# Reordered loads, batched rotary copies and one more step of lag in an eight-core encoder block

### What does this kernel compute?

```python
a = rms_norm(h, g_mix)
qa, ka, va, qd, kd, vd, gate_na, gate_dil = split(a @ w_in)      # 8 + 12 heads of 64
y_na  = neighborhood_attention(qa, ka, va, rpb)                   # 8x16 window of a 64-wide grid, bias per head
y_dil = dilated_attention(rotary(qd, pos), rotary(kd, pos), vd)   # dilations 1, 4, 16, merged by denominators
mixed = sigmoid(gate_na) * (y_na @ W_A) + sigmoid(gate_dil) * (y_dil @ W_B)
h += mixed @ W_o
h += relu(rms_norm(h) @ W_up)**2 @ W_down
h += sigmoid(rms_norm(h) @ W_g) * (p @ W_p)
return rms_norm(h)
# rotary(x): x1, x2 = halves of a head; [x1*cos - x2*sin, x2*cos + x1*sin]
```

### What does the change do?

NLAG, DLAG and VLAG each grow by one, and the rings for q, k and v by one, one and two buffers. The first x tiles are issued ahead of the constants; dmask, wv and wqk[1] are issued later. The values are loaded one step earlier from step 10 on. Stores of aT come every third step in place of every step, the conversions every third step in place of every second (and in the dilated stage every third in place of every fourth), and the two halves of a bias table in two steps. cos and sin are stored four times in DRAM, so that one DMA loads them for a step in place of four. The copies of dilation 1 are issued after steps 3 and 7 of a unit, 8 copies of 128 KB each time.

```diff
--- before.py
+++ after.py
@@ -25,9 +25,9 @@
...
 LAG = 3
-NLAG = 3
-DLAG = 10
-VLAG = 8
+NLAG = 4
+DLAG = 11
+VLAG = 9
 N_LOADS = 24
...
@@ -261,7 +261,7 @@
...
     v_d = nc.dram_tensor("v_keep", [4, NG, 128, 768], BF16).ap()
-    cs_d = nc.dram_tensor("cs_keep", [2, 32, SEQ], F32).ap()
+    cs_d = nc.dram_tensor("cs_keep", [NG, 4, 32, 2, 512], F32).ap()
     order = slot_order()
...
@@ -300,9 +300,9 @@
...
                 wqk = [sb(phn, f"wqk{i}", [128, 8, 256], BF16) for i in range(2)]
-                qT = [sb(phn, f"qT{i}", [128, 512], BF16) for i in range(4)]
-                kT = [sb(phn, f"kT{i}", [128, 4, 128], BF16) for i in range(5)]
-                vv = [sb(phn, f"vv{i}", [128, 4, 192], BF16) for i in range(4)]
+                qT = [sb(phn, f"qT{i}", [128, 512], BF16) for i in range(5)]
+                kT = [sb(phn, f"kT{i}", [128, 4, 128], BF16) for i in range(6)]
+                vv = [sb(phn, f"vv{i}", [128, 4, 192], BF16) for i in range(6)]
                 bz = [sb(phn, f"bz{i}", [128, 2, 480], F32) for i in range(2)]
...
@@ -404,10 +406,6 @@
...
             w = Waiter(e, at)
-            e.dma_start(out=identb[:], in_=identb_d[:, :]).then_inc(const_in.up(by=16), 16)
-            e.dma_start(out=cst[:], in_=cst_d[:, :]).then_inc(const_in.up(by=16), 16)
-            e.dma_start(out=gmix[:], in_=grows_d[0:1, :].partition_broadcast(128)).then_inc(const_in.up(by=16), 16)
-            e.dma_start(out=dmask[:], in_=dmask_d[:, :]).then_inc(const_in.up(("const",), by=16), 16)
 
...
@@ -430,23 +428,22 @@
...
                 w.wait_ge("cso", half, tab)
-                dst = cs_d[tab].rearrange("f (q h j) -> q h f j", q=4, h=2)
                 for q in range(4):
-                    e.dma_start(out=dst[q, half], in_=cst_out[2 * half + tab][32 * q:32 * q + 32, :]).then_inc(
+                    src = cst_out[2 * half + tab][32 * q:32 * q + 32, :].unsqueeze(1).broadcast_to([32, 4, 512])
+                    e.dma_start(out=cs_d[2 * q + half, :, :, tab, :].rearrange("r f j -> f r j"), in_=src).then_inc(
                         cso_out.up(("cs_kept",), by=16), 16)
 
-            def load_bias(p):
+            def load_bias(p, hi):
                 if p >= 2:
-                    for hi in range(2):
-                        w.wait_ge("biased", 32 * (p - 2) + 31, hi)
+                    for k in range(2):
+                        w.wait_ge("biased", 32 * (p - 2) + 31, k)
                 if p == 1:
...
                         w.wait_ge("free", "an", NT - 1 - j)
-                for hi in range(2):
-                    e.dma_start(out=bias[p % 2][:, hi], in_=rpbx_d[2 * p + hi].rearrange("p (i c) -> p i c", i=4)).then_inc(
-                        bias_in[p % 2].up(("bias", p), by=16), 16)
+                e.dma_start(out=bias[p % 2][:, hi], in_=rpbx_d[2 * p + hi].rearrange("p (i c) -> p i c", i=4)).then_inc(
+                    bias_in[p % 2].up(("bias", p), by=16), 16)
 
...
@@ -477,16 +474,11 @@
...
                     w.wait_ge("cs_kept")
-                    for r in range(4):
-                        e.dma_start(out=cs[i][32 * r:32 * r + 32, :, :], in_=cs_d[:, :, 512 * n:512 * n + 512].rearrange("a f t -> f a t")).then_inc(
-                            cs_in[i].up(("cs", dc), by=16), 16)
-
-            def arrange(u, cols, key):
-                if key[1] >= 24 and key[1] % 8 >= 3:
-                    w.wait_ge("qkd", key[1] - 3)
-                j = key[1] % 3
-                if key[1] >= 8:
-                    w.wait_ge("arranged", u - 1)
+                    e.dma_start(out=cs[i][:, :, :], in_=cs_d[n].rearrange("r f a t -> (r f) a t")).then_inc(cs_in[i].up(("cs", dc), by=16), 16)
+
+            def arrange(u, part, cols):
+                j = 2 * (u % 2) + part
+                w.wait_ge("arranged", u - 1)
                 w.wait_ge("na_end")
...
@@ -496,43 +488,50 @@
...
                                         in_=AB[64 * k + 32 * hi:64 * k + 32 * hi + 32, half, cols]).then_inc(
-                                qkd_in[j].up(key, ("arranged", u), by=16), 16)
+                                qkd_in[j].up(("qkd", u, part), ("arranged", u), by=16), 16)
 
...
                 w.wait_ge("rot", dc, 1)
-                if g == 0:
-                    arrange(u, slice(512 * n, 512 * n + 512), ("qkd", dc))
+                if g == 0 and n in (3, 7):
+                    arrange(u, n // 4, slice(2048 * (n // 4), 2048 * (n // 4) + 2048))
                 elif n == 7:
-                    arrange(u, slice(0, SEQ), ("qkd", dc))
-
-            for t in range(3):
-                load_norm_x(t)
-            for t in range(3, 7):
+                    arrange(u, 0, slice(0, SEQ))
+
+            load_norm_x(0)
+            e.dma_start(out=gmix[:], in_=grows_d[0:1, :].partition_broadcast(128)).then_inc(gmix_in.up(("gmix",), by=16), 16)
+            load_norm_x(1)
+            e.dma_start(out=identb[:], in_=identb_d[:, :]).then_inc(const_in.up(by=16), 16)
+            e.dma_start(out=cst[:], in_=cst_d[:, :]).then_inc(const_in.up(("const",), by=16), 16)
+            for t in range(2, 7):
                 load_norm_x(t)
             for m in range(N_NA + NLAG + 1):
-                if 2 <= m <= N_NA + 1:
+                if 2 <= m < 10:
                     load_v(m - 2)
+                if m == 10:
+                    load_v(8)
+                if 10 <= m <= N_NA:
+                    load_v(m - 1)
                 if m < 7:
...
                         load_norm_x(4 * (m + 1) + j + 3)
-                if m == 0:
-                    load_bias(0)
+                if m < 2:
+                    load_bias(0, m)
+                if m == 3:
+                    e.dma_start(out=dmask[:], in_=dmask_d[:, :]).then_inc(dmask_in.up(("dmask",), by=16), 16)
                 if 1 <= m < 9:
                     keep_v(m - 1)
-                if m == 8:
-                    load_bias(1)
-                if 8 <= m < 16:
-                    keep_aT(m - 8)
+                if m in (8, 9):
+                    load_bias(1, m - 8)
+                if 8 <= m < 32 and m % 3 == 2:
+                    keep_aT((m - 8) // 3)
                 if m in (9, 11):
                     load_pos((m - 9) // 2)
-                if m == 16:
-                    for half in range(2):
-                        for tab in range(2):
-                            keep_cs(half, tab)
-                if m in (12, 20):
-                    load_bias(m // 8 + 1)
+                if 16 <= m < 20:
+                    keep_cs((m - 16) // 2, m % 2)
+                if m in (12, 14, 20, 22):
+                    load_bias(m // 8 + 1, m % 4 // 2)
                 if m >= NLAG + 2:
...
@@ -606,8 +605,8 @@
...
             e.dma_start(out=wqk[0][:], in_=wN_d[0].rearrange("p (k n) -> p k n", k=8)).then_inc(wqk_in[0].up(("wqk", 0), by=16), 16)
-            e.dma_start(out=wv[:], in_=wNV_d.rearrange("p (k n) -> p k n", k=8)).then_inc(wv_in.up(("wv",), by=16), 16)
-            e.dma_start(out=wqk[1][:], in_=wN_d[1].rearrange("p (k n) -> p k n", k=8)).then_inc(wqk_in[1].up(("wqk", 1), by=16), 16)
+            for i in range(2):
+                e.memset(vst[i][:, :, :, 64:128], 1.0).then_inc(pool_done.up(("vst_ones", i)), 1)
 
...
@@ -663,8 +662,7 @@
...
                     if u and DIL_ORDER[(u - 1) % 3] == 0:
-                        w.wait_ge("qkd", dc - 2)
-                        w.wait_ge("qkd", dc - 3)
+                        w.wait_ge("qkd", u - 1, 0)
                 for half in range(2):
...
@@ -695,8 +693,8 @@
...
                 norm_rstd(t)
-            for i in range(2):
-                e.memset(vst[i][:], 1.0).then_inc(pool_done.up(("vst_ones", i)), 1)
+                if t == 1:
+                    e.dma_start(out=wv[:], in_=wNV_d.rearrange("p (k n) -> p k n", k=8)).then_inc(wv_in.up(("wv",), by=16), 16)
             for m in range(N_NA + NLAG + 1):
...
@@ -706,12 +704,14 @@
...
                         scale_y(("na", c), [osb[hi][osr[hi].held("na", c)] for hi in range(2)])
+                if m == 2:
+                    e.dma_start(out=wqk[1][:], in_=wN_d[1].rearrange("p (k n) -> p k n", k=8)).then_inc(wqk_in[1].up(("wqk", 1), by=16), 16)
                 if m in (8, 16):
...
                         wqk_in[(m // 8 + 1) % 2].up(("wqk", m // 8 + 1), by=16), 16)
-                if 8 <= m < 32 and m % 2 == 1:
-                    convert((m - 9) // 2)
+                if 10 <= m < 32 and m % 3 == 1:
+                    convert((m - 10) // 3)
                 if m == 29:
...
@@ -730,10 +730,8 @@
...
                         load_wdv(dc // 8)
-                    if dc % 4 == 3:
-                        convert(11 + dc // 4)
-                if dc == N_DIL:
-                    convert(23)
+                if 5 <= dc <= 50 and dc % 3 == 2:
+                    convert(8 + (dc - 5) // 3)
                 if dc >= DLAG + 2 and unit(dc - DLAG - 2)[2] == 0:
...
@@ -913,11 +911,9 @@
...
                 bk = [banks[SC + sc.take(w, "dil", x, hi)] for hi in range(2)]
```

(22 more changed lines are left out.)

### What does the profiler show before the change?

How to read it: one execution, slowest core, us unless ns; L and a number is a source line. 1 busy time by engine, 2 the same in 40 slices (tenths; PEclk the granted TensorE clock), 3 DMA queues, 4 the chain that set the end, 5 groups by cost and what they waited for, 6 DMA issues and landing times.

```text
span 2517.3 us, 37861 instructions; the slowest of 8 cores (2478.8 to 2517.3 us)
## 1 busy us (share of the span) xinstructions
PE 2150.1 (85%) x12808; PEld 1078.7 (43%) x13040; DVE 1059.0 (42%) x1462; ACT 895.7 (36%) x1424; POOL 635.5 (25%) x681
## 2 busy tenths in 40 slices
PE   2785579567786772999999999999999999999797
PEld 1442344234454451444444444444444444444343
DVE  3564567554595451331431531531431432432322
ACT  2564568304353442231430430431431431422312
POOL 3451224343254322210410410400400401401203
PEclk9998889789998985999999999999999999999898
DMA  6537876566665646644374364364374373364250
GB/s 161 190 110 178 204 165 101 115 123 124 131 124 122 127 84 157 261 168 151 118 251 151 122 237 159 119 234 153 115 251 151 101 268 134 119 226 147 88 178 34
DMA packets 101964, 387.09 MB, mean 154 GB/s; under 512 B 13328, under 2 KB 44048, under 8 KB 72976
## 3 DMA queue, kind: packets, MB, share of 16 engines
q1 hardware_dynamic: 93520, 347.42, 42.7%
q0 software_dynamic: 8256, 37.23, 9.5%
HBM read 370.44 MB, written 63.96 MB: 173 GB/s over the span
## 4 chain that ended last, share of the span: by engine, by line
PE 70%; DMA 9%; SPq 6%; issue 5%; DVE 4%; ACT 3%; POOL 3%; DVEq 0%; ACTq 0%; POOLq 0%
PE bank L1054 18%; PE bank L1066 17%; PE bank L1024 4%; PE bank L1029 4%; PE bank L1080 4%; PE bank L1092 4%; SPq L497 4%; DMA s_vv<-v_keep 3%; PE bank L817 3%; PE bank L1035 2%; PE bank L907 2%; DMA s_xb<-x 2%; PE bank L893 2%; DMA s_cs<-cs_keep 2%; PE bank L827 1%
## 5 line engine op out<-in xcount | busy, mean ns | idle before, releaser
L1054 PE MATMUL bank<-s_cT,s_slot 128*128 128x512 bf16 x2007 | 442.9, 380 | 2.3 <-issue 0.2
L1066 PE MATMUL bank<-s_slot,s_uT 128*128 128x512 bf16 x2008 | 441.2, 379 | 2.1
L1054 PEld LDWEIGHTS bank<-s_cT,s_slot 128*128 128x128 bf16 x2048 | 200.9, 98 | 243.0 <-issue 2.8
L1066 PEld LDWEIGHTS bank<-s_slot,s_uT 128*128 128x128 bf16 x2048 | 200.4, 98 | 241.6
L1545 DVE TENSOR_TENSOR s_uT<-s_sg 128x512 bf16<-128x512 f32 x256 | 177.3, 692 | 277.5 <-ACT s_sg L1298 277.5
L1523 DVE TENSOR_TENSOR s_hh<-bank,s_hh 128x512 f32<-128x512 f32 x128 | 88.5, 691 | 435.0 <-PE bank L1066 383.7
L750 POOL TENSOR_SCALAR s_stat<-s_stat 128x1 f32<-128x1 f32 x96 | 27.9, 291 | 959.8 <-ACT s_junk L1262 956.4
L1262 ACT ACTIVATE s_junk<-s_hh 128x1024 bf16<-128x1024 f32 x96 | 101.3, 1056 | 461.8 <-DVE s_hh L1523 429.9
L1298 ACT ACTIVATE s_sg<-bank 128x512 f32<-128x512 f32 x256 | 152.9, 597 | 300.2 <-PE bank L1054 299.3
L893 PE MATMUL bank<-s_aT,s_wdl 128*128 128x512 bf16 x723 | 187.8, 405 | 25.4 <-DVE s_t L1441 17.7
L1380 DVE SCALAR_TENSOR_TENSOR s_bz<-bank,s_bias 128x480 f32<-128x480 f32 (+2 forms) x256 | 148.3, 620 | 112.9 <-PE bank L846 97.4
(11 more groups left out here) (102 smaller groups left out, 2752.9 us busy)
## 6 DMA issues: line engine op xcount, KB each, us to landing
s_slot<-wSb SPq DMA_DIRECT2D x192, 1024.0 KB, 5.7
wSb<-wS POOLq DMA_DIRECT2D x24, 1024.0 KB, 11.3
s_cs<-cs_keep SPq DMA_DIRECT2D x192, 128.0 KB, 3.9
s_xb<-x SPq DMA_DIRECT2D x32, 512.0 KB, 4.0
s_hh<-x SPq DMA_DIRECT2D x8, 2048.0 KB, 15.3
out<-s_hh SPq DMA_DIRECT2D x32, 512.0 KB, 8.2
s_bias<-rpbx SPq DMA_DIRECT2D x8, 1472.0 KB, 16.7
aT_keep<-s_aT SPq DMA_DIRECT2D x8, 1024.0 KB, 16.7
```

Source lines behind the costliest of these rows:

```text
L1054: m = e.matmul(bk[:, :], lhsT=wu[:, fc % 4, kc, :], rhs=cT[:, kc, :], start=(kc == 0), stop=(kc == 7))
L1066: m = e.matmul(bks[tt][:, :], lhsT=uT[:, fc, tt * 128:(tt + 1) * 128], rhs=wd[:, k, :], start=(fc == 0), stop=(fc == 31))
```

### How fast was the old version?

| | before |
|---|---|
| median of 3 runs | 2513.14 us (2511.74 to 2515.79) |
| profiled execution: time, span of the slowest core | 2518.35 us, 2517.3 us |
| spans of the eight cores | 2478.8 to 2517.3 us |
| TensorE / VectorE / ScalarE / GpSimd busy | 2150.1 / 1059.0 / 895.7 / 635.5 us |
| TensorE busy in 200 to 300 us, granted clock | 25.45 + 29.76 us, 0.76 and 0.80 |
| TensorE busy in 0 to 1000, 1000 to 2517 us | 679.4, 1470.7 us |
| DMA share in 0 to 25, 200 to 250, 250 to 300 us | 0.89, 0.89, 0.97 |
| TensorE busy in 500 to 600, 600 to 700, 700 to 800 us | 71.25, 74.36, 78.18 us |
| copies AB to qd and kd | 32 of 256 KB and 128 of 32 KB |
| loads of cos and sin | 192 of 128 KB |

### Faster or slower?

Faster: a run takes 3.2% less time than it did.

The changed kernel takes 2433.57 us (median of 4 runs), where the kernel before took 2514.47 us (median of 4): a ratio of 0.9677, 95% interval 0.9655 to 0.9699, or about 81 us. In some runs of every kernel the cores of one die show a lower granted clock and take longer; all ratios here leave such runs out, the medians do not. The prediction said 2412 us.

The account below looks back on a forecast made before the run. The prediction took TensorE as busy nearly throughout the last stage, so gains come from the first 990 us, TensorE being idle about 320 of the first 1000. Terms 12 + 50 + 45 - 6 = 101 us gave 2412 us, range 2370 to 2465.

Parts of the forecast that it names:

- The start, 12 us gained: At the kernel's start, x issued first should land some 12 us earlier, and all 12 us were counted as gain.
- Neighbourhood attention, 50 us gained: Neighbourhood attention: earlier value loads, with stores and conversions thinned, cover most of TensorE's 65.9 us of waits for values; 50 us.
- Dilated attention, 45 us gained: Dilated stage: fewer copies and table loads shorten SyncE's issuing, then VectorE's and TensorE's own work sets the pace; 45 us.
- 57 + 20 us: Dilated stage: the most that fewer copies (57 us) and fewer table loads (20 us) take off the chain.
- GpSimd's waits at the unit boundaries stay: Dilated stage: GpSimd's 91.4 us of waits between units remain, since AB still has one buffer.
- The longer lags, one step of 6 us at the end: End of the dilated stage: the extra lag adds one step of 5 to 6 us, counted as a 6 us loss.
- The sum of 101 us: Whole kernel: the total gain, 12 + 50 + 45 - 6 = 101 us.

### Why the prediction held the time, and which of its steps were wrong

The main cause of the 81 us is that transfers which an engine waits for land sooner or are issued sooner: the values, the copies from `AB` into `qd` and `kd`, and the tables of cos and sin. Several parts of the change work on this, and they need one another. By stages (median over the cores) neighbourhood attention got 49 us shorter and the dilated stage 42 us; the start and the last stage hardly changed. The part whose return costs most is the steps at which GpSimd issues the weight conversions, which write 1 MB each: with stores of aT and conversions back at their old steps the kernel had a ratio of 0.9821 in place of 0.9677, 36 us lost, and with the stores alone back 0.9674, nothing lost. With the value loads as late as before, 15 us were lost; with the copies of dilation 1 back at one batch a step, 13 us; with four table loads a step 3 us, inside the interval. The new lags cost 15 us: without them the ratio was 0.9616. Each of these differences is uncertain by 7 to 10 us.

Point by point:

- *The start, 12 us gained: wrong, about 3 us measured and not told from nothing.* The prediction let x land earlier and counted that to the end. The first transpose did come at 19.2 us in place of 29.4 (medians). But with the old start put back the ratio was 0.9691 against 0.9677, inside the intervals, and by the last norm the difference had shrunk to 3.6 us. The norms, which take x in for 160 us, hardly ended sooner for having begun sooner.
- *Neighbourhood attention, 50 us gained from value loads two steps further ahead of their use and thinner traffic, the higher clock included: right in size and means, 49 us measured.* The 65.9 us of waits for values vanished, and the granted clock of this stage on the slowest core was 0.93 in place of 0.85. The two means are of unequal worth: value loads issued two steps later alone cost 15 us, stores and conversions together 25 us of this stage, and the stores of aT, which take 1024 KB each and look the heaviest, none of that by themselves. Nor is it by the waits for values alone that the traffic acts: with stores and conversions bunched TensorE did not wait for values at all, but VectorE waited 27.0 us in place of 15.0 for the token positions, and the stores of y took 9.7 us to land in place of 4.3 (median).
- *Dilated attention, 45 us gained because SyncE issues fewer small DMAs: the size right, 42 us, the reason only in part.* The prediction took up to 57 + 20 us off the chain for the 96 copies and 144 table loads less. Put back singly, they cost 13 and 3 us; both together were not put back. A share of a chain says where it passed, not what is lost without it. Also, an issue is not of fixed cost: of the 1280 copies of the kernel before on its eight cores, 67 took SyncE over 3 us to issue, and all 67 began within 8 us after GpSimd had issued a conversion, which holds for only 21% of all copies. So a part of the issuing on the chain was likely due to the conversions; no run shows how much.
- *GpSimd's waits at the unit boundaries stay: the step that failed.* GpSimd adds each unit into the one buffer `AB` and can't begin the next unit before the copies out of it have landed. These waits fell from 91.4 to 72.6 us over the five boundaries, and the boundaries themselves from 109.5 to 83.6 us. The prediction looked at the number of buffers of AB, which is unchanged, and not at what else ran on the DMA engines at that moment. The old conversion steps (dc = 7, 11, 15, ...) include the end of every unit; the new ones miss four of the five boundaries. Moving the 16 conversions by at most two steps onto the unit ends, and nothing else, brought the boundaries to 105.3 us and cost 15 us: the 256 KB copies then landed in 8.6 to 9.8 us in place of about 6. The one boundary that has a conversion either way took 17.5 and 18.0 us. The Trainium skill says in "DMA: Bandwidth & Descriptors", section "Rules for kernel authors", that transfers issued from different engines run on the same 16 DMA engines and interleave; this trace agrees, as the conversions are issued by GpSimd and the delayed copies by SyncE.
- *The longer lags, one step of 6 us at the end: mis-sized, 15 us measured.* The tail did cost 4 us (58.6 against 54.3 us after the last projection). The rest is at the other end of the stage: one more step of neighbourhood attention runs within the dilated stage's first unit, which takes 74.1 us against 64.5 us. And the waits that the lags cover were worth little by then: with the old lags TensorE waited 19.9 us for values on the slowest core, but neighbourhood attention took only 2 us more, and in the dilated stage the scores waited 2.7 us for kd and the boundaries were shorter (77.7 against 83.6 us).

The sum of 101 us was 20 us too high: the start (about 9 us) and the lags (about 9 us) make that, on paper. That the dilated stage came out near its term is partly luck: the boundaries gave some 20 us that were not counted, and the issuing, as far as parts put back singly show it, gave less than was counted.

How the parts combine matters too. The parts put back singly cost 36 + 15 + 13 + 3 + 3 us, and the lags give 15: 55 us, not 81, though the intervals alone, some 30 us on this sum, could hide that gap. The stage lengths are steadier (395.2 to 398.1 us of dilated stage in the changed kernel and the three that leave this stage alone), and by them the same parts put back come to 40 of the 49 us in neighbourhood attention, but to 14 of the 42 us in the dilated stage. The other direction is sharper: the conversions' new steps on the kernel before gave a ratio of 0.9997, nothing, while the whole change without the new steps of conversions and stores gave 45 us (0.9821), and those of the stores are worth nothing by themselves. In the trace of that kernel the new steps did make neighbourhood attention 22 us and the boundaries 16 us shorter. But the four conversions that left neighbourhood attention ran in the dilated stage, where SyncE was still issuing four table loads a step, and eight copies a step in dilation 1; VectorE's waits for the tables rose from 37.3 to 65.4 us and the steps inside the units took 19 us more. In the changed kernel the steps inside the units take 297.6 us, against 291.5 us with stores and conversions at their old steps, so there the four cost 6 us at most. What accounts for the rest of the 42 us in the dilated stage is open: copies and table loads were not put back together, nor either of them with the conversions. The rings of q, k and v, and the biases loaded in halves, were not tried singly either.

### What carries over to other kernels?

Place bulk transfers by their phase against the transfers that something waits for, not only by their mean rate: two steps of shift, at the same traffic, cost 15 us here. A rearrangement can fail alone and pay with another, since traffic that leaves one stage lands in the next, so test it in both directions, alone and undone. Ask of each added step of lag what its wait is worth in time, not only whether it covers one; here it took 20 us of waits for values off TensorE, won 2 us of the stage by it and lost 15 us over all.

### What did the runs show of the hardware?

- An issue of a copy on SyncE takes 0.59 us in the median, but several us just after GpSimd has issued a conversion. One copy to `qd` of the kernel before took 7.03 us to issue at 831.51 us, where GpSimd had issued a conversion at 830.08 us. Over its eight cores 67 of 1280 copies took over 3 us (the longest 7.76), all within 8 us after a conversion. Of the 512 copies of the changed kernel 19 took that long, 16 of them so soon after a conversion; with the conversions moved onto the unit ends it was 91, all of them so. From the timelines of GpSimd and of SyncE before:

```profile
830.08 0.55 POOL L641 DMA_DIRECT2D wSb<-wS  x1
...
830.33 0.51 SPq L497 DMA_DIRECT2D s_qd<-s_AB  x1
830.89 0.58 SPq L497 DMA_DIRECT2D s_kd<-s_AB  x1
831.51 7.03 SPq L497 DMA_DIRECT2D s_qd<-s_AB  x1
838.59 0.59 SPq L497 DMA_DIRECT2D s_kd<-s_AB  x1
```

- Copies within the on-chip memory do not get slower in proportion to their size here: in the kernel with the small ones back 32 KB took 2.5 to 2.6 us to land and 256 KB 5.3 to 5.8 us, in the same stretch. The same section of "DMA: Bandwidth & Descriptors" in the Trainium skill advises coalescing small transfers; the runs agree in direction, by 13 us for the copies, while for the table loads, 128 KB each, the 3 us are not resolved.
